# Regrouping the first loads of a streaming-encoder kernel: x in halves, a weight quarter first on its queue, norm scales on GpSimd's queue, parameters behind the third weight unit

### What is the reference?

```python
for i in range(DEPTH):                       # DEPTH = 2
    h = rms_norm(x, g_mix[i])
    proj = h @ w_in[i]                       # 1024 x 4864
    qa, fa, ia, ga, qb, kb, vb, gate_a, gate_b = jnp.split(proj, split_points, axis=-1)
    ya = hgrn2_mixer(qa, fa, ia, ga, lb_all[i], hgrn_norm[i])   # gated linear recurrence
    yb = swa_mixer(qb, kb, vb, q_norm[i], k_norm[i], sinks[i])  # sliding-window attention
    merged = sigmoid(gate_a) * (ya @ w_pa[i]) + sigmoid(gate_b) * (yb @ w_pb[i])
    x = x + merged @ w_o[i]
    h2 = rms_norm(x, g_ffn[i])
    x = x + (swiglu(h2, ...) if i % 2 == 0 else moe_swiglu(h2, ...))   # dense, then top 2 of 8
    x = x + sigmoid(rms_norm(x, g_ple[i]) @ w_ple_gate[i]) * (p[i] @ w_ple_up[i])
```

### Which lines change?

- x comes in two halves of 512 columns instead of four quarters of 256, with two semaphores instead of four. SyncE's queue is now x half 0, unit 0 quarter 1, x half 1, quarters 2 and 3, unit 1, unit 2, then the six parameter loads, router, sinks, p, unit 3.
- Quarter 0 of unit 0 is the first transfer on ScalarE's queue. The load of g_mix moves from there to GpSimd's queue, between the memset of the ones and the other constants.
- WAKE is 8.
- ScalarE splits unit 2 before it waits for `lb_diffs` and takes the exponential.
- VectorE makes the low part of unit 2 before `other_params`, `bound_exponents` and `bounds`.
- TensorE transposes the other parameters two k blocks later, between k = 5 and k = 6 of the F columns, within unit 1.

```diff
-WAKE = 9
+WAKE = 8
...
-            for k in range(UNIT // BANK):
-                cols = slice(k * SEQ, (k + 1) * SEQ)
-                sp.dma_start(x[:, :, cols], x_in[0].rearrange("(t p) d -> p t d", p=P)[:, :, cols]).then_inc(x_loaded[k], 16)
-                if k:
-                    sp.dma_start(raw[:, 0, k * BANK:(k + 1) * BANK], MIX_UNITS[0][0][:, k, :]).then_inc(
-                        raw_filled[0] if k == UNIT // BANK - 1 else first_filled[k], 16)
+            def load_quarter(k):
+                sp.dma_start(raw[:, 0, k * BANK:(k + 1) * BANK], MIX_UNITS[0][0][:, k, :]).then_inc(
+                    raw_filled[0] if k == UNIT // BANK - 1 else first_filled[k], 16)
+
+            for half in range(2):
+                cols = slice(half * BANK, (half + 1) * BANK)
+                sp.dma_start(x[:, :, cols], x_in[0].rearrange("(t p) d -> p t d", p=P)[:, :, cols]).then_inc(x_loaded[half], 16)
+                load_quarter(half + 1)
+            load_quarter(3)
             load_unit(1, MIX_UNITS[0][1])
+            load_unit(2, MIX_UNITS[0][2])
             for base, w in ((FFN_GAIN, g_ffn), (PLE_GAIN, g_ple)):
...
-            load_unit(2, MIX_UNITS[0][2])
             sp.dma_start(router[:, :, :], w_router[0].rearrange("(k p) e -> p k e", p=P)).then_inc(router_loaded, 16)
...
             nc.gpsimd.memset(ones[:, :], 1.0).then_inc(ones_written, 1)
+            pool.dma_start(param_rows[MIX_GAIN:MIX_GAIN + DEPTH * KD, :],
+                           g_mix.rearrange("l (k p) -> (l k) p", p=P)).then_inc(gains_first, 16)
...
                 first_high_part(5)
                 split[0] = 2
+                keep_up(MIX0)
                 act_e.wait_ge(lb_diffs, 1)
                 nc.scalar.activation(lb_tmp[:, 1:3, :], lb_tmp[:, 1:3, :], ACT.Exp).then_inc(lb_exps, 1)
-                keep_up(MIX0)
...
-            load_first()
+            act_e.dma_start(raw[:, 0, 0:BANK], MIX_UNITS[0][0][:, 0, :]).then_inc(first_filled[0], 16)
...
                 first_low_part(pair + 1)
-                if pair == 3:
-                    other_params()
-                    bound_exponents()
             first_low_part(5)
             split[0] = 2
+            keep_up(MIX0)
+            other_params()
+            bound_exponents()
             bounds()
-            keep_up(MIX0)
             constants()
...
-                pe.wait_ge(x_loaded[pair], 16)
+                pe.wait_ge(x_loaded[pair // 2], 16)
...
-                    if norm == 0 and k == per:
+                    if norm == 0 and k == per + 2:
                         flip_other_params()
```

More of the change, by code:

```diff
@@ L299, in last_act_ps @@
             return ps[:, 6:8, :].rearrange("p t (k c) -> p k t c", k=4)[:, 2 * part:2 * part + 2]
-        x_loaded = [sem(f"x_pair{j}_loaded") for j in range(KD // 2)]
+        x_loaded = [sem(f"x_half{j}_loaded") for j in range(2)]
         ones_written = sem("ones_written")
@@ L874, in embedding @@
                                              scale=rstd[:, t:t + 1]).then_inc(ple_gate_ready, 1)
[L876 to L880, removed]
             def first_high_part(part):
```

### What did one profiled run look like?

The page is one execution under the profiler, slowest core; times in us unless marked ns, Lnnn a source line. Parts: engine busy times, 40 slices in busy tenths (PEclk is TensorE's granted clock), DMA queues, the critical chain, the costliest instruction groups (busy, mean ns, idle before and its releaser), DMA issues.

```text
span 1629.6 us, 22050 instructions
## 1 busy us (share of the span) xinstructions
PE 1617.5 (99%) x8480; PEld 1331.4 (82%) x8480; DVE 1284.4 (79%) x1065; ACT 1096.4 (67%) x913; POOL 109.4 (7%) x82
## 2 busy tenths in 40 slices
PE   9999999999999999999999999999999999999998
PEld 7888888888888887888888888888888888888886
DVE  7876654454568767988998998898898898898886
ACT  6665543433556656778778778778778778778774
POOL 0100000000001000140010010010010010010010
PEclk9999999999999999999999999999999999999999
DMA  9444565565553445999999999999999999999991
GB/s 329 172 156 155 190 197 181 184 204 181 180 188 132 131 178 217 394 366 377 396 381 355 394 392 354 393 394 356 395 384 350 396 391 352 395 390 354 393 396 65
DMA packets 202992, 480.20 MB, mean 295 GB/s; under 512 B 9116, under 2 KB 12796, under 8 KB 202940
## 3 DMA queue, kind: packets, MB, share of 16 engines
q1 hardware_dynamic: 198892, 465.93, 78.1%
q0 software_dynamic: 3872, 13.27, 2.9%
q10 hardware_dynamic: 176, 0.27, 0.1%
HBM read 470.90 MB, written 8.40 MB: 294 GB/s over the span
## 4 chain that ended last, share of the span: by engine, by line
PE 94%; DVE 3%; issue 1%; ACT 1%; DMA 1%; SPq 0%; ACTq 0%
PE ps L1547 29%; PE ps L1549 29%; PE ps L1548 28%; PE ps L1559 2%; PE ps L1997 1%; DVE w_lo L947 1%; PE ps L1556 1%; PE ps L1554 1%; PE ps L1555 1%; PE ps L1562 1%; DMA raw<-in_w_in 1%; PE ps L2027 0%; PE ps L1880 0%; PE ps L1721 0%; DVE hT_lo L1032 0%
## 5 line engine op out<-in xcount | busy, mean ns | idle before, releaser
L947 DVE TENSOR_TENSOR w_lo<-raw,w_hi 128x2048 fp32r<-128x2048 f32 x440 | 1002.3, 2289 | 217.5 <-ACT w_hi L616 217.1
L616 ACT ACTIVATE w_hi<-raw 128x2048 fp32r<-128x2048 f32 x440 | 842.6, 1918 | 325.3 <-PE ps L1549 319.7
L1547 PE MATMUL ps<-w_hi,hT_hi 128*128 128x512 f32 (+1 forms) x1536 | 605.3, 394 | 3.2 <-DVE w_lo L1506 1.1
L1549 PE MATMUL ps<-w_hi,hT_lo 128*128 128x512 f32 (+1 forms) x1536 | 595.7, 388 | 0.0
L1548 PE MATMUL ps<-w_lo,hT_hi 128*128 128x512 f32 (+1 forms) x1536 | 594.9, 387 | 0.0
L1547 PEld LDWEIGHTS ps<-w_hi,hT_hi 128*128 128x128 f32 x1536 | 288.5, 188 | 67.4 <-DVE w_lo L947 5.4
L1549 PEld LDWEIGHTS ps<-w_hi,hT_lo 128*128 128x128 f32 x1536 | 288.4, 188 | 60.3
L1548 PEld LDWEIGHTS ps<-w_lo,hT_hi 128*128 128x128 f32 x1536 | 288.8, 188 | 55.5
L1547 PE MATMUL ps<-w_hi,inner_hi 128*128 128x512 f32 x592 | 232.8, 393 | 0.0
L1549 PE MATMUL ps<-w_hi,inner_lo 128*128 128x512 f32 x592 | 230.7, 390 | 0.0
L1548 PE MATMUL ps<-w_lo,inner_hi 128*128 128x512 f32 x592 | 230.4, 389 | 0.0
(11 more groups left out here) (285 smaller groups left out, 836.8 us busy)
## 6 DMA issues: line engine op xcount, KB each, us to landing
raw<-in_w_moe_gate SPq DMA_DIRECT2D x112, 1024.0 KB, 7.8
raw<-in_w_moe_up SPq DMA_DIRECT2D x112, 1024.0 KB, 8.6
raw<-in_w_moe_down SPq DMA_DIRECT2D x112, 1024.0 KB, 8.3
raw<-in_w_in SPq DMA_DIRECT2D x37, 1024.0 KB, 5.9
raw<-in_w_dense_gate SPq DMA_DIRECT2D x14, 1024.0 KB, 5.1
raw<-in_w_dense_up SPq DMA_DIRECT2D x14, 1024.0 KB, 5.1
raw<-in_w_dense_down SPq DMA_DIRECT2D x14, 1024.0 KB, 4.9
raw<-in_w_o SPq DMA_DIRECT2D x8, 1024.0 KB, 5.1
```

The costliest lines, as they stand in the source:

```text
L616: nc.scalar.activation(w_hi[:, n % SLOTS, :], raw[:, n % RAW_SLOTS, :], ACT.Copy).then_inc(high_ready, 1)
L947: nc.vector.tensor_tensor(w_lo[:, n % SLOTS, :], raw[:, n % RAW_SLOTS, :], w_hi[:, n % SLOTS, :].bitcast(F32), ALU.subtract).then_inc(low_ ...
L1547: nc.tensor.matmul(o, x_parts[0][x_cols], parts[0], start=first, stop=False)
L1549: return nc.tensor.matmul(o, x_parts[1][x_cols], parts[0], start=False, stop=last)
```

### How long did it take before?

| | |
|---|---|
| median of 3 runs | 1630.96 us (1630.82 to 1631.17) |
| the profiled execution | 1631.34 us, of which the span in the trace is 1629.6 us |
| TensorE busy | 1617.5 us, 99% |
| VectorE, ScalarE, GpSimd busy | 1284.4, 1096.4, 109.4 us |
| moved by DMA | 480.20 MB, mean 295 GB/s |

### What did the forecast say?

TensorE's own sequence, 94% of the chain, was taken as the bound; VectorE's late unit 3 starts unit 5 at 40.54 instead of 38.06, +2.5 us with TensorE's 0.3 gain inside, on 1630.96: 1633.4 us, range 1631.8 to 1634.4.

### Faster or slower?

About level: a run takes 0.19% more time than it did.

The changed kernel takes 1634.04 us (median of 19 runs, 1633.37 to 1634.96), the kernel before 1630.96 us (median of 19, 1629.74 to 1632.17). The ratio is 1.0019, 95% interval 1.0013 to 1.0026: 3.1 us slower, 0.19%, where 2.5 us were forecast. The profiled execution took 1633.47 us, with a span of 1631.7.

The account below looks back on a forecast made before the run.

Parts of the forecast that it names:

- The order: ScalarE and VectorE, units 2 to 5: ScalarE's wait for VectorE delays unit 3 by 2.6 us; unit 5 starts 2.5 us later.
- from the first square to the end of unit 3's low part is 6.45 us: ScalarE's squares through VectorE's unit 3: 6.45 us as before, so unit 3 is ready at 27.0 instead of 24.43.
- 13.37 us: VectorE from unit 3 ready through constants, masks, unit 4 and memsets to unit 5 ready: 13.37 us as before, at 40.4.
- nearly 3 us: ScalarE's idle time from about 17.4, ahead of the exponential at 20.47: nearly 3 us.
- The loads: Early transfers: unit 1 lands 0.55 us sooner, at 12.2; unit 2 at 15.45, with 0.1 us lost to parameter loads.
- the 4 to 7 stretch rises to 392: Transfers from 4 to 7 us, x in 2 KB runs: 392 GB/s instead of 321, worth 0.55 us.
- The 2 to 4 stretch: Transfers from 2 to 4 us, at 234 GB/s: their rise too was the upper bound, 1.35 us saved, not the forecast.
- The norm scales: Load on GpSimd's queue: lands at 4, between 3.0 and 6.0, ahead of the last dummy product; first norm 0.5 to 0.9 us sooner.
- The stalls: TensorE waits for VectorE at unit 3 and at unit 4, over 1 us each, where before there were none.
- Rival (a): TensorE at the low clock through all of unit 1: +6.6 us, 1637.6 us; with anything else still slower, chance 0.13.
- (b): VectorE's delay of unit 3 is absorbed, TensorE's gain of 0.3 to 0.5 us remains: 1630.6 us; chance 0.07.
- (c): The stall is there but half is given back, by cover behind unit 5: +1.0, 1632.0 us; chance 0.10.

Follow-up runs that it names:

- run 1: Kernel before, with only the changed order: ScalarE's exponential behind unit 2's high part, VectorE's parameter work behind its low part; 1634.10 us against 1631.15.
- run 5: Changed kernel with ScalarE's wait and exponential behind the two squares instead of ahead of them; 1632.02 us against 1631.14 for the kernel before.
- run 9: Changed kernel with the norm scales on ScalarE's queue, behind the first weight quarter; 1633.21 us against 1631.06 for the kernel before.
- run 6: Changed kernel with 14 dummy products instead of 8; 1633.08 us against 1631.14 for the kernel before.
- run 3: Changed kernel with the norm scales on ScalarE's queue again, ahead of the first weight quarter; 1633.10 us against 1631.15 for the kernel before.
- run 2: Changed kernel with ScalarE's and VectorE's order, parameter loads and their transpose as before; 1632.42 us against 1631.15 for the kernel before.
- run 7: Kernel before with only the load of g_mix moved to GpSimd's queue; 1631.16 us against 1631.14.
- run 4: Changed kernel with engine order, parameter loads, their transpose and the norm scales' queue as before; 1630.18 us against 1631.15 for the kernel before.
- run 8: Kernel of run 4 with unit 1 split in a quarter, a quarter and a half, and small work around the units moved; 1630.24 us against 1631.14.
- run 10: Kernel of run 4 measured a second time, beside the kernel of run 8; 1630.44 us against 1631.06 for the kernel before.
- run 11: Kernel of run 8 measured a second time; 1630.02 us against 1631.06 for the kernel before.

### Why was the prediction right, point by point?

**The order (right, and now shown).** The step "from the first square to the end of unit 3's low part is 6.45 us" measured 6.52 (20.75 to 27.27), "13.37 us" to unit 5 measured 13.38, and "nearly 3 us" of idle ScalarE 2.95. Run 1 isolates it at +2.95 us, run 5 takes most of it away by moving two lines. If unit 2's high part starts at A, the working has unit 5 at A + 25.04 (15.5 to 40.54), so that its shift against 38.06 is A - 13.02. Five kernels with this order:

| kernel | A | A - 13.02 | shift of unit 5 | slower than before |
|---|---|---|---|---|
| run 1 | 16.26 | 3.24 | 3.15 | 2.95 |
| changed | 15.77 | 2.75 | 2.64 | 3.08 |
| run 9 | 15.21 | 2.19 | 2.09 | 2.15 |
| run 6 | 15.05 | 2.03 | 1.93 | 1.94 |
| run 3 | 14.77 | 1.75 | 1.65 | 1.95 |

The one number A explains them all: the shift of unit 5 is 0.1 us less than the working has it, each time. Only the changed kernel's median is 0.4 us above its shift, within what the intervals (2 to 3 us wide) allow.

**The loads (right in kind, too small).** I took 0.55 us for unit 1 and 0.65 for unit 2; it was 1.0 and 1.3. The term "the 4 to 7 stretch rises to 392" was 404 GB/s. The 2 to 4 stretch did not rise (218). Together these stretches moved 217 KB more (3 us x 83 less 2 us x 16), 0.55 us at 392. The other 0.4 us of unit 1's gain is in the bytes: 3.67 MB had moved when it landed before (12.76 us at a mean of 288 GB/s), 3.53 MB now (11.78 at 300), so less of the other transfers came in between; my sum had nothing for that, and which transfers these were no run shows. The six parameter loads were 26 KB, not 34, which leaves the 0.1 us as it is.

**The norm scales (wrong).** "I take 4, ahead of TensorE's last dummy product" is the step that failed: they landed at 6.5, outside even the bound of 6.0. Hence the first norm at 7.53 and not half a microsecond or more ahead of 6.86, and unit 1's first product at 16.3 and not 14.7. Runs 3, 6 and 9 show the pieces: late scales, a clock that fell behind the pause, and ScalarE busy with unit 1 when unit 2 had landed. They cost 0.7 to 1.0 us at A: with the clock held (run 6), or the scales first (run 3), A is the landing (15.05, 14.77), in the changed kernel 15.77 and in run 9 15.21.

**Two errors that cancelled.** For A I had 15.5, from a late landing; it came out as 15.77, from an early landing (14.8) and a late ScalarE. This, not the accuracy of the two terms, is why 1633.4 was near.

**The stalls.** I expected TensorE to wait over 1 us at unit 3 and again at unit 4. With its own front late it waited at unit 4 alone (1.06 us); in run 1, where the front was on time, at both (1.30 and 1.05). The end is set by VectorE either way.

**Rival (a), the low clock,** happened in part: not as a rise that failed to come, but as a fall from 8.5 to 11.9 us. Its 6.6 us, for a low clock through all of unit 1, did not come. But it was wrong that unit 0 is paced by the other engines and swallows a short delay: from 8.06 to 13.14 the chain is TensorE's, and ScalarE waits 0.53 and 1.12 us for its transposes. Against run 6, where the clock held, A is 0.72 us and unit 5 0.71 us later, and this is inside the 3.1 us. TensorE's own path was early by 2.8 us in my numbers (40.54 less 37.71), not 2.6; that path is not where the low clock acted. In run 2, where VectorE's late chain isn't there, the late front shows in the time, 1.3 us and a wide spread. **Rivals (b) and (c)** are excluded: the shift of unit 5 is whole at 448 us (2.64 and 2.79).

### What carries over to other kernels?

An instruction that waits in the middle of an in-order queue is paid for by all that stands behind it: before a tiny step is moved behind a big one, follow what it waits for, and put the work that needs nothing (here two squares) between. A tiny load on which the first compute hangs goes ahead of the bulk, on the quickest queue; behind it, its 8 KB took 4.8 to 5.1 us and not 2.4 to 2.8. When early loads are made faster, look for the first engine with no cover left (here VectorE at unit 5, 0.26 us), for that one decides whether anything arrives.

### What did the runs show of the hardware that I had not expected?

- After 3.8 us of dummy products and a pause of 1.8 us, TensorE's clock fell 1.9 us behind the end of the pause and stayed at 1.2 GHz for 3.4 us (8.5 to 11.9). With fourteen dummy products and a pause of 0.55 us (run 6) it stayed up, and so it did in the kernel before with pauses of 0.7 and 1.2 us once it had risen. The length of the pause alone doesn't decide it: in run 7, with nine dummy products and a pause of 0.55 us, the low pace lasted to about 10 us, and in run 2, which starts like the changed kernel, to about 13 us without a rise in between.
- The column of the granted clock reads 1.00 from the start, also where TensorE keeps the low pace: in run 7 from 6 to 8 us, while eight transposes take 1.97 us and not 1.09. The column shows the falls behind the first rise; the first rise itself is read from the instructions' spacing.
- With x in runs of 2 KB instead of 1 KB the transfers of 4 to 7 us moved 404 GB/s and not 321, and so in every run: 387 to 407 with x in halves, 305 to 337 with x in quarters. The order of the queue differs between them too, which no run takes apart. From 2 to 4 us it was 257 to 290 with halves and the norm scales first (runs 3, 4, 8, 10 and 11), and 203 to 218 with halves and the scales later.
- TensorE has stalls of 0.3 to 0.9 us which the trace ascribes to nothing and which some executions have and others not: at about 519 us in the profile of before (0.65), none there in that of the changed kernel, and at 80.60 in run 6 (0.55). Therefore the two spans differ by 2.1 us, though the shift just ahead was 2.8. One profile for each kernel can't be trusted to a microsecond at its end; the place where the change acts can.
